# Softmax heads as weights times activations times W_v, with two more ring slots from item 35 to 51

## The edit

The value panels are no longer projected for 256 tokens. Softmax weights (normalised, times the key tokens' norm) are taken before that product: two new items `xf` (the same 1 MB pieces of prompt activations as `xt`) are split into high and low parts and multiplied by the weights' high and low parts, which gives 2048 x 32 per head (`zf`); `W_v` then comes in the layout of the `qr` items and is multiplied in plain float32, once by `zf` (the heads' outputs) and once by the core's own 34 columns (the values that are outputs). The order becomes `qr` 17, `xf` 0 and 1 (items 30, 31), `qr` 18 and 19, `v` 0 to 7 (items 34 to 41), `xt` (42, 43), `gv` (44 to 51), `out` from 52 on. Scores move from step 30 to 23, their softmax from 34-40 to 25-29; the four GLA heads' steps move to 29-36 and the sample's value pages to 33-40. Half of `xl`, which no panel needs behind item `xf` 0, holds two more slots for items 35 and 36 on, until item 52.

```diff
-    out += some("qr", 17, 18) + some("v", 0, 8) + some("qr", 18, 20) + some("xt", 0, 2) + some("gv", 0, 8)
+    out += some("qr", 17, 18) + some("xf", 0, 2) + some("qr", 18, 20) + some("v", 0, 8) + some("xt", 0, 2) + some("gv", 0, 8)
...
-SUM_STEPS, EXP_STEPS, DECAY_STEPS, SCORE_STEPS, WEIGHT_STEPS = (29, 31, 33, 36), (30, 32, 35, 37), (31, 35, 36, 37), (34, 35, 36, 38), (35, 36, 37, 39)
+SUM_STEPS, EXP_STEPS, DECAY_STEPS, SCORE_STEPS, WEIGHT_STEPS = (29, 30, 31, 33), (29, 30, 31, 33), (30, 31, 32, 34), (30, 31, 33, 35), (31, 32, 34, 36)
...
-KEY_STEPS, VALUE_STEPS = [17 + 13 * j // PAGES for j in range(PAGES)], (35, 36, 37, 39, 40, 41, 43, 45)
+KEY_STEPS, VALUE_STEPS = [17 + 13 * j // PAGES for j in range(PAGES)], range(33, 33 + PAGES // 2)
...
+         35: (SLOTS + 10, (("w_used", XF0 - 1),)), 36: (SLOTS + 11, (("w_used", XF0 - 1),))}
+LEAVING, LEFT = (SLOTS + 10, SLOTS + 11), OUT0
...
+        if w == LEFT:
+            free = [slot for slot in free if slot not in LEAVING]
...
+            def take_blocks(i):
+                for n in range(4 * i, 4 * i + 4):
+                    act.wait_ge(S("zf_ps"), n + 1)
+                    for e in range(2):
+                        b = 2 * n + e
+                        ins = act.activation(zf[:, b, :], blocks_bank(n)[:, 256 * e:256 * e + 256], copy, scale=gains[:, G_MIX, b:b + 1])
+                    ins.then_inc(S("zf_sb"), 1)
...
+                ch.link(dve.reciprocal(sm[:, 6:8], sm[:, 4:6]))
+                for g in range(2):
+                    ins = stt(sc[:, g, :], sc[:, g, :], sm[:, 6 + g:7 + g], rstd[:, 0:NP_], ALU.mult, ALU.mult)
+                ins.then_inc(S("sc_p"), 1)
+            def fox_weights_low():
+                dve.wait_ge(S("pt_sb"), 1)
+                tt(flat(ptl), bank[6][:, :], flat(pth), ALU.subtract).then_inc(S("pt_lo"), 1)
...
+            def fox_blocks(w, i):
+                hs = PANEL_OF[w] % HIS
+                hi = whi[:, hs, :].rearrange("p (c k d) -> p c k d", c=2, k=2)
+                lo = los[slot_of(w)].rearrange("p (c k d) -> p c k d", c=2, k=2)
+                for n in range(4 * i, 4 * i + 4):
+                    if n >= 3:
+                        pe.wait_ge(S("zf_sb"), n - 2)
+                    for e in range(2):
+                        b = 2 * n + e - 8 * i
+                        out, c, cols = blocks_bank(n)[:, 256 * e:256 * e + 256], b // 4, slice(P * (b % 4), P * (b % 4) + P)
+                        for k in range(2):
+                            mm(out, hi[:, c, k, cols], pth[:, k, :], start=k == 0, stop=False)
+                            mm(out, hi[:, c, k, cols], ptl[:, k, :], start=False, stop=False)
+                            last = mm(out, lo[:, c, k, cols], pth[:, k, :], start=False, stop=k == 1)
+                    last.then_inc(S("zf_ps"), 1)
...
+            def fox_values(w, n, q):
+                raw = raws[slot_of(w)]
+                for b in range(4):
+                    for j in range(4):
+                        h = 4 * n + j
+                        mm(bank[6 - 3 * n][OWN * j:OWN * j + OWN, 0:P], zf[:, 4 * q + b, OWN * h:OWN * h + OWN],
+                           raw[:, 512 * b + P * j:512 * b + P * j + P], start=q == 0 and b == 0, stop=q == 3 and b == 3)
+                whole_depth(w, bank[n], q)
...
+                elif stage == "v":
+                    if i == 0:
+                        pe.wait_ge(S("zf_sb"), 8)
+                    elif i == 4:
+                        pe.wait_ge(S("e_exp"), GH)
+                    fox_values(w, i // 4, i % 4)
```

More of the change, by code:

```diff
@@ L79 @@
 POS = {item: w for w, item in enumerate(ORDER)}
-PANELS = [w for w in range(ITEMS) if ORDER[w][0] in ("k", "v", "gk", "mk", "mv")]
+PANELS = [w for w in range(ITEMS) if ORDER[w][0] in ("k", "xf", "gk", "mk", "mv")]
 PANEL_OF = {w: p for p, w in enumerate(PANELS)}
-VALUE_PANELS = [("v", i) for i in range(H)] + [("mv", i) for i in range(XH)]
-TURNS = [POS[p] + (1 if p[0] == "mv" else 2) for p in VALUE_PANELS[:-1]]
-SUM_STEPS, EXP_STEPS, DECAY_STEPS, SCORE_STEPS, WEIGHT_STEPS = (29, 31, 33, 36), (30, 32, 35, 37), (31, 35, 36, 37), (34, 35, 36, 38), (35, 36, 37, 39)
+PROJECTED = [w for w in PANELS if ORDER[w][0] != "xf"]
+TOKEN_ITEMS = [w for w in range(ITEMS) if ORDER[w][0] in ("xf", "xt")]
+TURNS = [POS["mv", i] + 1 for i in range(XH - 1)]
+XF0, XF1, V0, V_END = POS["xf", 0], POS["xf", 1], POS["v", 0], POS["v", 7] + 1
+SUM_STEPS, EXP_STEPS, DECAY_STEPS, SCORE_STEPS, WEIGHT_STEPS = (29, 30, 31, 33), (29, 30, 31, 33), (30, 31, 32, 34), (30, 31, 33, 35), (31, 32, 34, 36)
 GV_ITEMS = [(0, 0), (1, 0), (0, 1), (1, 1), (2, 0), (3, 0), (2, 1), (3, 1)]
@@ L114, in ring @@
             used = (("w_used", last[slot] + 1),)
-        last[slot], count[slot] = w, count.get(slot, 0) + 1
-        out.append((slot, used, count[slot]))
+        landed = slot - 2 if slot in LEAVING else slot
+        last[slot], count[landed] = w, count.get(landed, 0) + 1
+        out.append((slot, used, landed, count[landed]))
         free.append(slot)
@@ L289, in build @@
     sc, pt = tile("sc", A0, 2, NP_), tile("pt", A0 + 2048, 2, 2, P)
-    qr_tmp, qr_last = tile("qr_tmp", A0, 2, 512, parts=O), new("qr_last", 512, parts=O)
+    pth, ptl = tile("pth", A0 + 2048, 2, H * OWN, dt=f32r), tile("ptl", A0, 2, H * OWN, dt=f32r)
+    QL0 = place(2048)
+    qr_tmp, qr_last, oh = tile("qr_tmp", A0, 2, 512, parts=O), tile("qr_last", QL0, 512, parts=O), tile("oh", QL0, 2, P)
     x_own = tile("x_own", A0, C, O)
@@ L297, in build @@
     slots = [RING + ITEM * 4 * n for n in range(SLOTS)] + [PG0, GV0, G0 + 4096, S0, GT0 + 32,
-                                                      *(X0 + 6016 + ITEM * 4 * n for n in range(3)), KV0 + H * T * 4, A0]
+                                                      *(X0 + 6016 + ITEM * 4 * n for n in range(3)), KV0 + H * T * 4, A0, X0 + 16384, X0 + 24576]
     raws = [tile(f"raw{n}", off, ITEM) for n, off in enumerate(slots)]
@@ L378, in panel @@
             kind, i = ORDER[w]
-            first = {"v": 0, "mv": H}.get(kind)
-            return kind, i, None if first is None else first + i
+            return kind, i, i if kind == "mv" else None
         def panel_bank(w):
-            return bank[PANELS.index(w) % 2]
+            return bank[PROJECTED.index(w) % 2]
         def turned_bank(v):
@@ L389, in gated, with blocks_bank @@
         def gated(c):
-            return qr_last if c == 4 else qr_tmp[:, c % 2, :]
+            return qr_last if c == 4 else vo_low[:, c - 5, :] if c > 4 else qr_tmp[:, c % 2, :]
+        def blocks_bank(n):
+            return bank[(0, 1, 6)[n % 3]]
         def key_buffer(j):
@@ L409, in load @@
                     sp.wait_ge(S(name), value)
-                source = io["x_tm"][ORDER[w][1]] if ORDER[w][0] == "xt" else io["weights"][w - 2 * (w > XT0)]
+                source = io["x_tm"][ORDER[w][1]] if w in TOKEN_ITEMS else io["weights"][w - sum(w > t for t in TOKEN_ITEMS)]
                 sp.dma_start(raws[slot_of(w)], source).then_inc(S(arrival(w)[0]), 16)
@@ L577, in softmax_scale @@
             def softmax_scale(k):
[L578 removed]
+                act.wait_ge(S("sc_rec"), 1)
                 for g in range(2):
@@ L585, in take_pt, with take_fox_weights, take_heads @@
                 act.activation(pt.rearrange("p a b c -> p (a b c)"), b[:, :], copy).then_inc(S("pt_sb"), 1)
+            def take_fox_weights():
+                act.wait_ge(S("pt_ps"), 1)
+                act.activation(flat(pth), bank[6][:, :], copy).then_inc(S("pt_sb"), 1)
+            def take_blocks(i):
[5 more added lines that the diff above has]
+                    ins.then_inc(S("zf_sb"), 1)
+            def take_heads(n):
+                act.wait_ge(S("w_used"), POS["v", 4 * n + 3] + 1)
+                act.wait_ge(S("qr_done"), 5)
+                act.activation(oh[:, n, :], bank[6 - 3 * n][:, 0:P], copy)
             def head_decay(h):
@@ L647, in prompt_turn @@
                     qr_low(ORDER[w][1] // 4)
+                if ORDER[w][0] == "v" and ORDER[w][1] % 4 == 3:
+                    take_heads(ORDER[w][1] // 4)
+                    qr_low(5 + ORDER[w][1] // 4)
                 for v in range(len(TURNS)):
@@ L681, in prompt_turn @@
                     ins.then_inc(S("s0_dec"), 1)
-                elif w == 35:
+                elif w == 26:
                     softmax(0)
-                elif w == 34:
+                elif w == 32:
                     act.wait_ge(S("s_sub"), 1)
@@ L687, in prompt_turn @@
                     act.activation(w_new, w_new, ACT.Exp).then_inc(S("p_ready"), 1)
[L688 to L691, removed]
+                elif w == 29:
+                    take_fox_weights()
+                elif w in (XF0, XF1):
+                    take_blocks(w - XF0)
                 elif w == 44:
-                    act.wait_ge(S("fox_o"), 1)
-                    act.activation(xa[:, 0:H, 0:OWN], bank[2][:, 0:NP_].rearrange("p (a b) -> p a b", a=H), copy).then_inc(S("fox_own"), 1)
```

(112 more changed lines are left out.)

62 lines of the change are left out of this document (26 added, 36 removed).

## The computation

```python
h = rmsnorm(xp, g_mix[l])
fq, fk, fv, flogf, gq, gk, gv, gr, glog = mixer_inputs(h, w_in[l], ...)   # h @ w_in, split; fv is h @ W_v
s = einsum('bqhd,bkhd->bhqk', q, k) * scale + (db - dT)                   # causal, with the forget sums
p = softmax(s)
o_f = einsum('bhqk,bkhd->bqhd', p, fv)
# fv of the prompt and of the sample tokens are outputs too
```

## The kernel as it stood

| | before |
|---|---|
| time, median of 3 runs | 817.56 us (815.66 to 833.11) |
| profiled execution: its time / span of the slowest core | 814.5 / 812.6 us |
| busy: TensorE, VectorE, ScalarE, GpSimd | 620.1, 194.7, 145.0, 52.7 us |
| HBM read, mean rate over the span | 249.62 MB, 309 GB/s |
| chain that ended last | DMA 57%, TensorE 36%, VectorE 3% |

### One profiled run, no edit

One profiled execution on the slowest core, in us unless ns is written; L12 is line 12 of the kernel. 1 busy time (PEld: TensorE's weight loads), 2 busy tenths in 40 slices (PEclk: granted clock), 3 DMA queues, 4 the chain that ended last, 5 costly groups with the idle time before them and its releaser, 6 DMA issues.

```text
span 812.6 us, 8241 instructions; the slowest of 8 cores (800.9 to 812.6 us)
## 1 busy us (share of the span) xinstructions
PE 620.1 (76%) x3569; PEld 312.8 (38%) x3569; DVE 194.7 (24%) x322; ACT 145.0 (18%) x220; POOL 52.7 (6%) x50
## 2 busy tenths in 40 slices
PE   1899999999989775989998666666666666566662
PEld 0666786898835332567732111111111111111110
DVE  3423598945222142246010000000000000000003
ACT  5413342422120242034120000000000000000002
POOL 1100234220121000000000000000000000000000
PEclk9899999999999995999899999999999999999997
DMA  8999999894686999899999999999999999999990
GB/s 250 316 332 339 335 325 315 302 227 142 208 284 196 329 342 334 291 332 344 345 327 342 345 345 348 326 342 347 344 334 338 346 341 339 328 345 344 348 335 24
DMA packets 38333, 251.44 MB, mean 309 GB/s; under 512 B 4653, under 2 KB 4797, under 8 KB 10454
## 3 DMA queue, kind: packets, MB, share of 16 engines
q1 hardware_dynamic: 32634, 230.70, 83.9%
q0 software_dynamic: 5376, 19.95, 7.9%
q10 hardware_dynamic: 288, 0.27, 0.1%
HBM read 249.62 MB, written 1.28 MB: 309 GB/s over the span
## 4 chain that ended last, share of the span: by engine, by line
DMA 57%; PE 36%; DVE 3%; ACT 1%; issue 1%; SPq 1%; POOL 0%; ACTq 0%; DVEq 0%
DMA raw<-weights_dram 55%; PE bank L1168 7%; PE bank L1169 6%; PE bank L1170 6%; PE bank L1138 4%; PE bank L1147 2%; PE bank L1153 2%; DMA late_pages<-vc_dram,idx 2%; DVE lo L780 1%; PE bank L1384 1%; PE bank L1214 1%; ACT whi L533 1%; DVE x_tok L888 1%; PE bank L1181 1%; SPq L415 1%
## 5 line engine op out<-in xcount | busy, mean ns | idle before, releaser
L1147 PE MATMUL bank<-raw,xa 128*34 128x512 f32 x704 | 169.0, 609 | 80.6 <-DMA raw<-weights_dram 80.6
L1153 PE MATMUL bank<-raw,hid_t 128*34 128x512 f32 x352 | 85.5, 609 | 46.5 <-DMA raw<-weights_dram 46.5
L1147 PEld LDWEIGHTS bank<-raw,xa 128*34 128x34 f32 x704 | 37.0, 113 | 203.8 <-DMA raw<-weights_dram 140.7
L1168 PE MATMUL bank<-xh,whi 128*128 128x258 f32 x320 | 96.3, 301 | 11.4 <-DVE lo L780 11.4
L1170 PE MATMUL bank<-xh,lo 128*128 128x258 f32 x320 | 93.6, 292 | 0.0
L1169 PE MATMUL bank<-xl,whi 128*128 128x258 f32 x320 | 93.5, 292 | 0.0
L780 DVE TENSOR_TENSOR lo<-raw,whi 128x2048 fp32r<-128x2048 f32 x28 | 64.1, 2288 | 50.4 <-ACT whi L533 50.4
L533 ACT ACTIVATE whi<-raw 128x2048 fp32r<-128x2048 f32 x28 | 53.5, 1912 | 106.3 <-DMA raw<-weights_dram 91.2
L1168 PEld LDWEIGHTS bank<-xh,whi 128*128 128x128 f32 x320 | 64.1, 200 | 19.5 <-DVE lo L780 13.8
L1101 DVE SCALAR_TENSOR_TENSOR hid<-bank,tk,gate 34x512 f32<-34x512 f32 x11 | 8.3, 752 | 244.3 <-ACT gate L747 244.3
L1169 PEld LDWEIGHTS bank<-xl,whi 128*128 128x128 f32 x320 | 64.2, 200 | 0.1
(11 more groups left out here) (281 smaller groups left out, 521.8 us busy)
## 6 DMA issues: line engine op xcount, KB each, us to landing
raw<-weights_dram SPq DMA_DIRECT2D x212, 1024.0 KB, 32.0
x_raw<-x_fm_dram SPq DMA_DIRECT2D x4, 516.0 KB, 9.9
raw<-x_tm_dram SPq DMA_DIRECT2D x2, 1024.0 KB, 6.3
cc<-cc_dram SPq DMA_DIRECT2D x1, 1161.0 KB, 12.1
mem_more<-mem_fm_dram POOLq DMA_DIRECT2D x1, 1024.0 KB, 12.0
mem_raw<-mem_fm_dram POOLq DMA_DIRECT2D x1, 1024.0 KB, 11.2
s<-s_dram SPq DMA_DIRECT2D x1, 512.0 KB, 13.6
o_sts_dram<-s POOLq DMA_DIRECT2D x1, 512.0 KB, 9.9
```

The costliest lines, as they stand in the source:

```text
L1147: last = mm(out[HALVES[t], :], xa[:, 2 * i + j, :], raw[:, 512 * b:512 * b + 512], start=i == 0 and j == 0, stop=i == 7 and j == 1)
L1153: last = mm(wide(banks, n), stationary, raws[slot_of(w)][:, 512 * n:512 * n + 512], start=first, stop=final)
L1168: mm(out, whi[:, hs, cols], th[:, b, 0:n], start=b == 0, stop=False)
```

## On the chip

The edit cost 0.89% of the run time.

| | before | after |
|---|---|---|
| median | 816.61 us (4 runs) | 823.14 us (4 runs, 820.57 to 827.15) |
| ratio to before, 95% interval | | 1.0089 [1.0047, 1.0132] |
| profiled execution: its time / span of the slowest core | 814.5 / 812.6 us | 820.57 / 818.8 us |
| busy: TensorE, VectorE, ScalarE | 620.1, 194.7, 145.0 us | 603.4, 180.8, 137.4 us |
| HBM read, mean rate over the span | 249.62 MB, 309 GB/s | 251.72 MB, 309 GB/s |

The account below looks back on a forecast made before the run. From 150 to 270 us TensorE's order of work was taken as the bound, leaving 42 us of DMA idle; 36 us remained after two added transfers, 25 expected back. Likeliest was 791 us, within 776 to 809.

Parts of the forecast that it names:

- TensorE's work: 15 us less: Value panels and old head outputs removed, 51 us; products of weights and activations, 12 us, and value items, 24 us, added.
- The end is set by how many bytes are in at 265 us: Behind 265 us the waits are for weights arriving, 19.7 then 28.0 us, so later TensorE work hardly counts.
- Two more slots let the weights run ahead while TensorE waits: In the weight loads, two added slots let transfers go on during TensorE's waits; no separate size given.
- The value pages, whose 13.7 us landing stops TensorE at 225 us, are asked for by earlier steps: The sample's value pages are requested in earlier steps, against a 13.7 us landing said to stop TensorE; no separate gain given.
- 25 us of the 36 us of idle DMA are regained: From 150 to 270 us, 42 us of DMA stood idle; 36 obtainable after two more 1 MB transfers, 25 expected.
- VectorE's added work as a price: Scores and softmax move into steps where VectorE is already full; named as a cost, without a size.
- The way to the other side, 821 us: Bunched GLA chain and paired pages hold TensorE like the panels; 15 us become waits, two transfers leave 821 us.

## Afterwards

### Why the prediction was wrong

It forecast 791 us, faster; the kernel takes 823.14 us against 816.61 us, a ratio of 1.0089. The main cause is a wait that the change left in the queue of weight loads, and that now ended later because TensorE was held up by late pages. The load of the fifth GLA value item goes into a place that TensorE must first clear (the transposed prompt activations), and every later load stands behind it. In the profile after, the queue stood 37.5 us there, against 25.7 us before, with the DMA at 123 GB/s from 230 to 270 us; it was let on 10.6 us later (medians of the cores, 260.1 against 249.5 us), and the rest of the span, bound by transfers, took 557 to 558 us in both. TensorE came late because its steps with the sample's value pages now follow each other item by item, and it waited for pages that took 12 to 15 us to land. So the lead in weights that the change brought was lost: by 270 us both kernels had moved 76 MB (medians of the cores), and the changed one still had 2.1 MB more to read, 6 us at 340 GB/s. With that one load's wait put off by five items the changed kernel took 0.9976 of the time before; with the page steps two items apart from the third on, 0.9924; with both, 0.9805.

Point by point:

- *TensorE's work: 15 us less.* Right: over the whole execution its busy time fell from 620.1 to 603.4 us, by 16.7 us. A value item took 0.87 us for the heads (1.1 estimated) and 1.84 us for the own columns, save behind waits.
- *The end is set by how many bytes are in at 265 us.* Right, and it is what made the loss: at 230 us the changed kernel was 5.3 MB ahead, at 270 us 0.6 MB (counted from 150 us), with 2.1 MB more to move.
- *Two more slots let the weights run ahead while TensorE waits.* This step failed. Free slots don't help a queue that stands in order at a load waiting for something else. With the two slots left out the ratio was 1.0064, the same within the intervals, and the queue stood 19.3 us instead of 37.5, as it came there later.
- *The value pages, whose 13.7 us landing stops TensorE at 225 us, are asked for by earlier steps.* This failed too, and its reading of the profile with it: in the kernel before, TensorE was busy for 12.5 of the 15.4 us around that landing and waited 2.9 us; a transfer in the chain of waits is not the time for which an engine stands. The pages were asked for earlier, but needed earlier still. A pair is asked for when the pair two steps before has been used; the steps now followed each other every 3 to 4 us of TensorE work, since the panels of 5.95 us that had covered the landings were gone. The seventh pair was asked for at 218.5 us instead of 240.4, but TensorE was ready for it 8.6 us after the request, where before it came to it 19.9 us after; its second page took 15.3 us to land, with the DMA at 305 GB/s. TensorE waited 13.5 us on pages before the queue was let on, and the two value items behind the longer waits took 4.2 us more than the others, the first of them at a granted clock of 0.53.
- *25 us of the 36 us of idle DMA are regained.* Mis-sized for these two reasons: none were regained. With that load put off and the page steps spread, the transfers from 150 to 270 us rose from 27.2 to 34.9 MB, and by the ratios 23 us of time came back against the changed kernel, 16 us against the kernel before. The sum does not give the forecast either: 817.6 - 25 is 793 us, not 791.
- *VectorE's added work as a price.* The first new item, the product of softmax weights and activations, did start about 9 us later than the panel it replaced (163.2 against 153.9 us, medians of the cores). From that start until the queue was let on, 96.9 us passed, against 95.6 us before, and 12.0 of them were waits on pages; so, as an estimate, the late start ate most of the TensorE time saved up to there. With VectorE's 16 products of key pages left out in both kernels, the item started 4 us earlier, TensorE waited 4 us longer on pages, and the ratio between the two stayed at 1.0086. So no part of the loss was shown to be VectorE's, but only these 4 us of the late start were tested. With the page steps spread, the queue was let on at 248.8 us although the item started at 165.3 us.
- *The way to the other side, 821 us.* Its mechanism is the one that happened in half: the pages held TensorE. The GLA heads, which it named first, did not: after 185 us TensorE's list of waits has 1.3 us on VectorE as its only one of some size beside the pages. It missed that the load queue was what turned the stand into lost transfers.

Not settled: what the first new item would be worth if it started at 154 us; what the two slots are worth once the queue runs on; and what putting off the same load would bring in the kernel before, whose queue stood 25.7 us at it, so that part of the 16 us may not need the change.

### What to carry to other kernels

In a kernel bound by transfers, read the load queue's own waits first, and ask of each saved microsecond whether it lets a load start: slots and faster engines bring nothing across a load that waits, in order, for a late event. When work between waits gets shorter, the distance in items at which data is asked for has to grow with it. If transfers still pause, look for the one load that all others stand behind and move its place later in the order.

### What the runs showed of the hardware

Pages of 0.5 MB that GpSimd asked for took 12.4 and 15.3 us to land beside weights at 304 GB/s, and one took 16.3 us with the held load put off and the page steps spread. When the queue was let on at 264.8 us, the DMA went from 44 GB/s in the slice of 20.5 us up to 266 us to 319 GB/s in the next, and moved 332 GB/s in the 60 us behind 270 us. Behind a wait of 3.7 us, TensorE's granted clock was 0.53 for 5.2 us, and the same products took 1.87 + 3.35 us instead of 0.87 + 1.84.
